# Gate units of 512 moving columns in a two-layer mixer: latents by weight block, context by pairs of weight pieces

### What is the reference?

```python
z = h @ p["w_in"]
# ... four mixers give y_a, y_b, y_c, y_d, each of width 256
branches = (y_a * jax.nn.silu(a_gate), y_b * jax.nn.silu(g_gate),
            y_c * jax.nn.silu(r_gate), y_d * jax.nn.silu(d_gate))
gates = jax.nn.sigmoid(h @ p["w_mgate"])          # width 4 * 1024
merged = None
for i, y in enumerate(branches):
    term = gates[..., i * D_MODEL:(i + 1) * D_MODEL] * (y @ p["w_branch"][i])
    merged = term if merged is None else merged + term
out = merged @ p["w_out"]
```

### What does the change do?

A gate unit's moving operand becomes 512 columns wide. For the latents the weight block of 128 features stands still and the 512 latents move: two units a piece. For the context, the 128 tokens of `h` stand still and the two neighbouring pieces move, 2 x 256 columns: one unit for two pieces, after the first piece's own two. The context's part of `merged` so has tokens on the partitions, and eight transposes a layer (`msplit` with t == 0) turn it before the split. The split of token tile 1 moves from before the last gate unit to behind it. The second buffer of `tg` lies in the upper half of `catb`. A run of eight matmuls is taken in two halves in the gate units, so that side work can be laid between them; the clock of the plan counts 3 ticks for a half and 5 for a run of the other units, and `spread` goes by columns rather than by the number of runs. Cut to its core:

```diff
+TICKS, HALF_TICKS = 5, 3
...
+def columns(steps):
+
+    n = 0
+    for s in steps:
+        if isinstance(s, Step) and s.kind in ("pass", "ztok", "zfeat", "gate", "branch"):
+            u = s.of if s.kind == "pass" else s
+            width = 512 if u.kind in ("gate", "branch") else HALF if u.kind == "zfeat" else CW * (1 + u.pi)
+            n += (3 * 2 if s.kind == "branch" else s.seg[1] - s.seg[0]) * (width + 32)
+    return n
+
+
 def spread(main, side):
 
-    out, at = [], 0
-    for i, m in enumerate(main):
+    out, at, done, total = [], 0, 0, sum(columns(m) for m in main)
+    for m in main:
         out += m
-        upto = (i + 1) * len(side) // len(main)
+        done += columns(m)
+        upto = done * len(side) // total
...
-        def gates(i, pi, q):
-            c = chunk(l, "w_mgate", i * DM + q * CW, branch=i)
-            return c, [[Step("gate", l=l, n=c.n, blk=b, half=h),
-                        Step("branch", l=l, n=c.n, blk=b, half=h, j=2 * q + b, pi=pi)]
-                       for b in range(2) for h in range(2)]
+        def gates(i, pi):
+
+            out = []
+            for p in range(2):
+                qs = [2 * p, 2 * p + 1] if n_chunk[0] % 2 == 0 else [2 * p + 1, 2 * p]
+                ca, cb = (chunk(l, "w_mgate", i * DM + q * CW, branch=i) for q in qs)
+                own = lambda c, q, b: (c, [Step("gate", l=l, n=c.n, blk=b), Step("branch", l=l, n=c.n, blk=b, j=2 * q + b, pi=pi)])
+                both = (None, [Step("gate", l=l, n=ca.n, blk=2, c=cb.n), Step("branch", l=l, n=ca.n, blk=2, c=cb.n, j=4 * p, pi=pi)])
+                for k, (c, u) in enumerate([own(ca, qs[0], 0), own(ca, qs[0], 1), both, own(cb, qs[1], 0), own(cb, qs[1], 1)]):
+                    steps = []
+                    for q in range(3):
+                        for seg in ((0, KT // 2), (KT // 2, KT)):
+                            steps.append(Step("pass", l=l, n=u[0].n, q=q, of=u[0]))
+                            steps[-1].seg = seg
+                    u[0].seg = seg
+                    out += [[("chunk", c, 1, 1)] * (i == 0 and k in (0, 3)) + [s] for i, s in enumerate(steps[:-1])] + [u]
+            return out
...
-        p3 = [gates(0, 0, q) for q in range(4)]
+        p3 = gates(0, 0)
...
-        u = units(p8)
+        u = p8
+            u[44 + 5 * c] = u[44 + 5 * c] + [Step("gate_in", l=l, c=c)]
+        u[50] = u[50] + [Step("msplit", l=l, t=0)]
+        body += flat(u) + [Step("msplit", l=l, t=1)]
...
-                due.append((passes + delay, nxt[c.n]))
+                due.append((passes + TICKS * delay, nxt[c.n]))
                 for i, piece in enumerate(pieces(nxt[c.n])):
                     piece.k = 1
-                    at = passes + delay + int(gap * i)
-                    due += [(at, piece), (at + 1 * (delay > 1), Step("lowpart", of=piece))]
+                    at = passes + TICKS * (delay + int(gap * i))
+                    due += [(at, piece), (at + TICKS * (delay > 1), Step("lowpart", of=piece))]
             continue
...
         if e.kind == "pass":
-            passes += 1
-            out += [s for at, s in due if at == passes]
+            passes += TICKS if e.seg == (0, KT) else HALF_TICKS
+            out += [s for at, s in due if at <= passes]
...
-        tg = sb("tg", [P, 2, HALF])
+        tg = sb("tg", [P, 512])
+        tgs = [tg[:, :], catb[:, 512:1024]]
...
-                        nc.scalar.activation(tg[:, s.tg % 2, :], g[:, 0:HALF], ACT.Tanh, scale=0.5).then_inc(big_evac, 1)
+                        nc.scalar.activation(tgs[s.tg % 2], g[:, :], ACT.Tanh, scale=0.5).then_inc(big_evac, 1)
...
+                elif k == "msplit" and s.t == 0:
+                    act.wait_ge(mt_done, s.l + 1)
+                    nc.scalar.activation(h_hi[:, :, 0:P], TP[:, :].rearrange("p (k n) -> p k n", k=KT), ACT.Copy).then_inc(mh_done, 1)
...
                 elif k == "branch":
-                    half = slice(s.half * HALF, (s.half + 1) * HALF)
                     dve.wait_ge(bk_done, s.bk + 1)
                     dve.wait_ge(big_evac, s.before["big_act"])
-                    t_ = tg[:, s.tg % 2, :]
+                    if s.blk < 2:
+                        t_, prod, dst = tgs[s.tg % 2], BK[:, :], merged[:, s.j, P:TOK]
+                    else:
+                        t_, prod = (x.rearrange("p (b n) -> p b n", b=4) for x in (tgs[s.tg % 2], BK[:, :]))
+                        dst = merged[:, s.j:s.j + 4, 0:P]
                     if s.pi == 0:
-                        if s.j == 0 and s.half == 0:
+                        if s.j == 0:
                             dve.wait_ge(yh_done, s.before["ysplit"])
-                        V.scalar_tensor_tensor(out=merged[:, s.j, half], in0=t_, scalar=1.0, in1=BK[:, 0:HALF], op0=ALU.add,
-                                               op1=ALU.mult).then_inc(tg_used, 1)
+                        V.scalar_tensor_tensor(out=dst, in0=t_, scalar=1.0, in1=prod, op0=ALU.add, op1=ALU.mult).then_inc(tg_used, 1)
                     else:
-                        V.scalar_tensor_tensor(out=t_, in0=t_, scalar=1.0, in1=BK[:, 0:HALF], op0=ALU.add,
-                                               op1=ALU.mult).then_inc(bk_evac, 1)
+                        V.scalar_tensor_tensor(out=t_, in0=t_, scalar=1.0, in1=prod, op0=ALU.add, op1=ALU.mult).then_inc(bk_evac, 1)
                         dve.wait_ge(bk_evac, s.before["bkd"] + 1)
                         dve.wait_ge(tg_used, s.tg)
-                        V.tensor_tensor(merged[:, s.j, half], merged[:, s.j, half], t_, ALU.add).then_inc(tg_used, 1)
+                        V.tensor_tensor(dst, dst, t_, ALU.add).then_inc(tg_used, 1)
...
+                    V.tensor_tensor(h_lo[:, :, 0:P], TP[:, :].rearrange("p (k n) -> p k n", k=KT), h_hi[:, :, 0:P].bitcast(F32),
+                                    ALU.subtract).then_inc(ml_done, 1)
...
-                    token = s.kind in ("ztok", "out")
+                    token = s.kind in ("ztok", "out") or s.kind == "gate" and s.blk == 2
                     g = G[s.bank]
                     if token:
                         t = slice(s.t * P, (s.t + 1) * P)
                         order = [(h_hi, w_hi), (h_lo, w_hi), (h_hi, w_lo)]
                     else:
-                        half = slice(s.half * HALF, (s.half + 1) * HALF)
+                        toks = slice(P, TOK) if s.kind == "gate" else slice(s.half * HALF, (s.half + 1) * HALF)
                         c = slice(s.blk * P, (s.blk + 1) * P)
                         order = [(w_hi, h_hi), (w_hi, h_lo), (w_lo, h_hi)]
                     a, b = order[i]
-                    if i == 2:
-                        pe.wait_ge(lo_done, s.pieces if s.piece0 is None else s.piece0 + 1)
-                    for kt in range(KT):
+                    if i == 2 and s.piece0 is None:
+                        pe.wait_ge(lo_done, s.pieces)
+                    elif i == 2 and seg[0] == 0:
+                        pe.wait_ge(lo_done, s.piece0 + 1)
+                    for kt in range(*seg):
                         first, last = i == 0 and kt == 0, i == 2 and kt == KT - 1
                         if s.piece0 is not None and kt in (2, 4, 6) and i != 1:
                             pe.wait_ge(lo_done if i else hi_done, s.piece0 + kt // 2 + 1)
-                        if token and s.pi:
+                        if token and (s.pi or s.kind == "gate"):
                             ins = mm(g[:, :].rearrange("p (c n) -> p c n", c=2), a[:, kt, t], b[:, 0:2, kt, :], start=first, stop=last)
                         elif token:
                             ins = mm(g[:, 0:CW], a[:, kt, t], b[:, w, kt, :], start=first, stop=last)
                         else:
-                            ins = mm(g[:, 0:HALF], a[:, w, kt, c], b[:, kt, half], start=first, stop=last)
-                    if i == 2:
+                            ins = mm(g[:, 0:toks.stop - toks.start], a[:, w, kt, c], b[:, kt, toks], start=first, stop=last)
+                    if i == 2 and seg[1] == KT:
                         ins.then_inc(big_done, 1)
                 if k == "branch":
                     if s.bk_evac:
                         pe.wait_ge(bk_evac, s.bk_evac)
                     if s.bk_tg:
                         pe.wait_ge(tg_used, s.bk_tg)
-                    pe.wait_ge(yl_done, s.before["ysplit"] - 1 + s.half)
+                    pe.wait_ge(yl_done, s.before["ysplit"] - (s.blk == 2))
                     pe.wait_ge(lo_done, s.pieces)
-                    half = slice(s.half * HALF, (s.half + 1) * HALF)
                     c = slice(s.blk * P, (s.blk + 1) * P)
                     w = s.n % 2
                     for i, (a, b) in enumerate([(w_hi, y_hi), (w_hi, y_lo), (w_lo, y_hi)]):
                         for kt in range(2):
-                            ins = mm(BK[:, 0:HALF], a[:, w, KT + kt, c], b[:, kt, half], start=i == 0 and kt == 0, stop=i == 2 and kt == 1)
```

(79 more changed lines are left out.)

11 lines of the change are left out of this document (6 added, 5 removed).

### Where does the old version spend its time?

One profiled execution on the slowest core, in us unless ns is written; L12 is line 12 of the kernel. 1 busy time (PEld: TensorE's weight loads), 2 busy tenths in 40 slices (PEclk: granted clock), 3 DMA queues, 4 the chain that ended last, 5 costly groups with the idle time before them and its releaser, 6 DMA issues.

```text
span 1349.5 us, 25256 instructions
## 1 busy us (share of the span) xinstructions
PE 1321.6 (98%) x9325; PEld 1248.2 (92%) x9325; DVE 890.0 (66%) x1825; ACT 563.4 (42%) x1256; POOL 78.2 (6%) x99
## 2 busy tenths in 40 slices
PE   5899999999999999999999999999999999999997
PEld 2899999989998999999889999999999999999986
DVE  2687786457665589857875777654766657764355
ACT  1675565234553322223354666532455423223241
POOL 1000000010000001100010000001100000001000
PEclk9999999999999999999999999999999999999999
DMA  9422212122113333365442212122220143214322
GB/s 345 157 64 67 79 40 71 64 73 92 32 33 129 106 111 102 113 176 173 153 148 63 68 40 79 41 63 78 79 71 33 57 146 111 79 40 126 127 77 78
DMA packets 102397, 127.72 MB, mean 95 GB/s; under 512 B 4140, under 2 KB 84744, under 8 KB 102280
## 3 DMA queue, kind: packets, MB, share of 16 engines
q1 hardware_dynamic: 98088, 112.47, 25.6%
q0 software_dynamic: 4192, 13.65, 3.3%
HBM read 119.80 MB, written 6.31 MB: 93 GB/s over the span
## 4 chain that ended last, share of the span: by engine, by line
PE 96%; DVE 1%; issue 1%; DMA 1%; ACT 0%; SPq 0%; POOL 0%; DVEq 0%; ACTq 0%; POOLq 0%
PE G L1615 48%; PE G L1611 15%; PE G L1613 10%; PE BK L1630 8%; PE TO L1731 3%; PE TP L1717 3%; PE S L1708 2%; PE TP L1688 1%; PE S L1710 1%; PE S L1711 1%; PE BK L1645 1%; PE TP L1676 1%; DMA early_raw<-in_w_ada 1%; PE TO L1750 1%; PE S L1664 1%
## 5 line engine op out<-in xcount | busy, mean ns | idle before, releaser
L1615 PE MATMUL G<-h_hi,w_hi 128*128 128x320 f32 x1472 | 249.8, 312 | 0.0
L1615 PE MATMUL G<-h_hi,w_lo 128*128 128x320 f32 x1472 | 248.7, 311 | 0.0
L1615 PE MATMUL G<-h_lo,w_hi 128*128 128x320 f32 x1472 | 246.6, 310 | 0.0
L1228 DVE TENSOR_TENSOR w_lo<-w_raw,w_hi 128x512 fp32r<-128x512 f32 x312 | 205.7, 685 | 49.3 <-ACT w_hi L985 48.8
L1615 PEld LDWEIGHTS G<-h_lo,w_hi 128*128 128x128 f32 x1472 | 222.9, 188 | 0.0
L1615 PEld LDWEIGHTS G<-h_hi,w_hi 128*128 128x128 f32 x1472 | 221.3, 188 | 1.2 <-issue 0.7
L1615 PEld LDWEIGHTS G<-h_hi,w_lo 128*128 128x128 f32 x1472 | 222.0, 188 | 0.0
L985 ACT ACTIVATE w_hi<-w_raw 128x512 fp32r<-128x512 f32 x312 | 181.9, 624 | 54.1 <-DMA w_raw<-in_w_branch 32.4
L1080 ACT ACTIVATE tg<-G 128x320 f32<-128x320 f32 x128 | 55.6, 434 | 214.8 <-PE G L1615 209.2
L1127 ACT ACTIVATE work<-S,neg_max 128x640 f32<-128x640 f32 (+1 forms) x120 | 85.1, 709 | 119.8 <-DVE neg_max L1422 105.9
L1338 DVE SCALAR_TENSOR_TENSOR tg<-tg,BK 128x320 f32<-128x320 f32 x96 | 46.7, 487 | 101.9 <-PE BK L1630 92.3
(11 more groups left out here) (251 smaller groups left out, 1857.4 us busy)
## 6 DMA issues: line engine op xcount, KB each, us to landing
w_raw<-in_w_mgate SPq DMA_DIRECT2D x32, 1024.0 KB, 5.4
w_raw<-in_w_in SPq DMA_DIRECT2D x29, 1024.0 KB, 5.4
w_raw<-in_w_ada SPq DMA_DIRECT2D x17, 1024.0 KB, 5.1
w_raw<-in_w_branch SPq DMA_DIRECT2D x32, 256.0 KB, 5.6
w_raw<-in_w_out SPq DMA_DIRECT2D x8, 1024.0 KB, 5.0
early_raw<-in_w_ada SPq DMA_DIRECT2D x6, 1024.0 KB, 10.6
work<-gate_rows POOLq DMA_DIRECT2D x4, 512.0 KB, 4.9
za<-in_x_prompt POOLq DMA_DIRECT2D x2, 512.0 KB, 8.0
```

Source lines behind the costliest of these rows:

```text
L1228: V.tensor_tensor(w_lo[:, s.n % 2, a:b, :], raw_rows(s), w_hi[:, s.n % 2, a:b, :].bitcast(F32), ALU.subtract).then_inc(lo_done, 1)
L1615: ins = mm(g[:, 0:HALF], a[:, w, kt, c], b[:, kt, half], start=first, stop=last)
```

### How long did it take before?

| | |
|---|---|
| Median of 3 executions | 1351.69 us (1351.01 to 1352.26) |
| Span of the profiled execution | 1349.5 us |
| TensorE matmuls (PE) busy | 1321.6 us, 98% of the span, 9325 instructions |
| VectorE (DVE) busy | 890.0 us, 66%, 1825 instructions |
| ScalarE (ACT) busy | 563.4 us, 42%, 1256 instructions |
| DMA | 127.72 MB, mean 95 GB/s |
| Chain that ended last | PE 96%; DVE 1%; issue 1%; DMA 1% |
| Its largest lines | PE G L1615 48%; L1611 15%; L1613 10%; PE BK L1630 8% |

### What did the forecast say?

TensorE, busy for 98% of the span, was taken to bound the kernel. 1351.7 - 18.4 (matmuls) + 1.7 (transposes) + 2 (waits where gates end) = 1337.0 us, with 1333.5 to 1342.5 us holding it 8 times in 10.

### Did it help?

The edit cost 1.8% of the run time.

| | before | after |
|---|---|---|
| Median | 1351.37 us (1351.01 to 1352.26, 4 runs) | 1375.71 us (1373.74 to 1376.27, 4 runs) |
| Ratio to before, 95% interval | | 1.0176 (1.0162 to 1.0191) |
| Span of the profiled execution | 1349.5 us | 1371.9 us |

What follows compares the result with a forecast made beforehand.

Steps and rivals of the forecast that it cites:

- The matmuls' arithmetic: Gate and branch matmuls on TensorE: 3840 at 146.7 ns (563.2 us) become 2400 at 227 ns (544.8 us), so 18.4 us go.
- The transposes: Eight new transposes a layer on TensorE, 0.87 us a layer, 1.7 us in all.
- The end of the gates: Second output unit waits for the last gate unit's latents; 2.5 us chain against 2.88 us of matmuls; 1 us a layer allowed.
- New waits elsewhere: The sum held new waits only where gates end, 2 us; gate stretches were taken as gapless, VectorE and ScalarE as having slack.
- where weight pieces change: Next gate weight piece must be rounded within two units (13.6 us), not four (17.6 us); no time added to the sum.
- The strongest way to slower: Late rounding at both piece changes of all 16 pairs; 0.8 us each adds 25.6 us, near 1361 us; slower had chance 0.04.

### Why was the prediction wrong: the side work lost its distance?

The main cause: the change also alters how attention and retention steps (the side work) are laid between the gate matmuls, by columns rather than by number of runs, and this puts some of these steps next to each other. TensorE then waits for VectorE and ScalarE, whose results were ready before; in attention B at least 2.05 us of gate matmuls had lain between. With the old rule put back alone, the changed kernel takes 1355.5 us rather than 1375.7: 20.2 us of the 38.7 us by which the forecast of 1337.0 us was missed. The kernel before, given the new spacing alone, takes 1381.1 us rather than 1351.6. Both directions name the same cause. Its share depends on what else is mended: with the low parts of the weights queued later it is worth 14.1 us (1366.8 to 1352.7). Making the gaps between side steps as even as possible gave no more than the old rule (1356.8 us). The other half has several smaller causes, told below; all but one lie in how late VectorE is with its work.

Point by point:

- **The matmuls' arithmetic.** 3840 matmuls at 147 ns become 2400 at 227 ns, and 18.4 us go. The price of one was right where no side work runs beside it (24 in 5.44 us). Over the whole trace, the 512-column steps of the latents' gate matmuls average 229.2 ns without the waits, and those of all 512-column matmuls together come to 5.6 us over 226.7 ns each, against 0.5 us before; steps of 320 columns stayed at 146.7 ns. So the gain was some 5 us smaller than the term. What lengthens these steps was not tried.
- **The transposes.** 0.87 us a layer, as forecast.
- **The end of the gates.** 1 us a layer was allowed for the split of the last tile. In layer 0 the next unit came 0.49 us late, because the rounding of its weight piece stood behind the split in ScalarE's queue. The term was right.
- **New waits elsewhere.** This is the step that failed. The forecast looked for waits only where gates end, at 2 us in all, and where weight pieces change, at nothing, and took it that VectorE and ScalarE have slack (they were busy for 66% and 42% of the span). The spacing of the side work had no term. Matmul steps that lie more than 60 ns above the median step of their shape exceed it by 66.8 us in all before and by 100.4 us after: 33.6 us of new waits (33 to 35 by other groupings). With the old rule put back alone the same sum is 82.5 us. The diff showed the new rule, `upto = done * len(side) // total` in place of `(i + 1) * len(side) // len(main)`, and half runs of 0.91 us beside a last half with the branch of 2.27 us; two side groups can fall to one boundary under it, and this was not worked out.
- **The strongest way to slower** was to be late rounding, at the changes of weight pieces, with 1361 us. TensorE waited directly for ScalarE's rounding on one line of gate and output matmuls, 0.7 us in the whole run. Weights did matter, but through VectorE's queue: the low part of a piece, queued in the same tick as its high part, made VectorE wait for ScalarE (80.7 us in the changed kernel, 48.8 us before), with side work behind. The low parts queued 5 ticks later took 8.9 us off the changed kernel. Twice the chain runs through the load of a piece (6.3 and 5.8 us) that could start only when VectorE had released its buffer. The change also asks for a gate piece one run of matmuls sooner than before; what that alone does was not tried.

The sum in the trace closes: 1349.5 - 18.4 (matmuls) + 1.7 (transposes) + 5.2 (longer 512-column steps) + 33.6 (waits) = 1371.6, where the span is 1371.9 us.

The way from 1375.7 us down to the forecast, each step measured on top of the one before: old spreading rule -20.2 us; low parts later -2.8; VectorE's multiply and add of a gate unit (the evacuation) queued behind the attention or retention steps that follow -3.4, which makes 1349.3 us with nothing left out; evacuations on 320 columns only -4.2; VectorE's sums for the scale and shift of the normalised tokens (adaLN) on 64 of 512 columns only -2.7, which makes 1342.4 us. The 5.4 us that remain to 1337.0 are about the 5.2 us of longer steps; the waits are then 3.8 us above the kernel before, where the forecast allowed 2. The steps of 2.8 and 2.7 us are not sure by themselves: the intervals on their two sides overlap. The last two runs leave work out, so they show where the time is, not a way to have it. The sizes depend on the order: shortening the evacuations took 9.8 us in the changed kernel and 4.9 us with the old rule.

So the matmuls gave 18.4 us less some 5, and the new waits took 33.6; the fastest version that computes everything is 0.19% faster than the kernel before (ratio 0.9981, 0.9971 to 0.9991), not 1.1% as forecast.

### What carries over to other kernels?

When two streams of work are interleaved by hand, the distance between dependent steps is a resource: work out from the diff the smallest gap before and after, not the mean, since an engine that is idle a third of the time can still be late. Ask of every in-order queue what stands ahead of the step that the bound engine needs, and don't queue an operation in the same tick as the one of another engine that it waits for. Look for loops between queues, as here, where VectorE's low part releases the buffer for the load that the next low part waits for. A single mend may measure as nothing (VectorE's multiply and add behind the side work: 1356.3 against 1355.5 us) and be worth 3.4 us once another wait is gone.

### What did the runs show of the hardware?

In the changed kernel, matmuls step at 120.0 ns for 256 columns, 146.7 for 320 and 226.7 for 512 at a granted clock of 1.00 (the 2.4 GHz level), with a weight load before each: 13.3 ns above one column a cycle at each size. The Trainium skill, TensorE: Matmul & The Clock Gate, section "Wait — 56ns, not 53.3ns?", has N/2.4 GHz plus about 2.5 ns for matmuls back to back, 215.7 ns at 512 columns. The traces here show 226.7 ns, with rounded fp32 operands and a weight load before each matmul; for this kernel the measurement decides. Not expected: with 512 columns and the latents moving, the mean step under side work is 229.2 ns, while the 320-column gate steps of the kernel before, under the same side work, keep to 146.7 ns. Where no side work runs (600 to 625 us) the 512-column steps are 226.7 ns.

A long wait of TensorE cost more than its own length. In the version with the adaLN steps spread further apart, traced in an execution of 1356.75 us in which a weight piece landed late, TensorE stood still from 573.8 to 581.15 us; the granted clock was 1.00 up to 575 us and 0.50 (the 1.2 GHz level) from 580 to 585 us, and four 512-column matmuls there took 1.71 us (427 ns each), where four take 0.91 us at 1.00. Two stretches of it (us; busy time and count of PE, PEld, DVE, ACT, POOL; granted clock, DMA share, GB/s):

```profile
570.00:575.00 5.00, 3.78 (x17) 2.81 (x15) 0.34 (x1) 0.00 (x0) 0.00 (x0) 1.00 1.02 82
580.00:585.00 5.00, 3.85 (x13) 3.31 (x14) 2.63 (x6) 0.00 (x0) 0.00 (x0) 0.50 0.55 173
```
